# Gated linear attention on one Trainium2 core: the state carried per tile of 128 tokens instead of per chunk of 64

## The chip, the core and the metric

The kernel runs on one core of a Trainium2 chip. A core has a matrix engine (TensorE, in the profile PE, with its weight loads as PEld), a vector engine (VectorE, DVE), an activation engine (ScalarE, ACT), GpSimd (POOL) and SyncE (SP), which issues the loads of the weights. Matrix products are written to eight banks of PSUM, each 128 partitions by 512 floats; DVE and ACT read them from there. The metric is the device time of one execution in microseconds (us); lower is better.

## The reference

The program is a whole stack of layers on 512 tokens of width 1024: a short convolution, two feed-forward layers, dilated attention, a state-space mixer, gated linear attention (GLA) and a final norm. Only the GLA mixer is touched. Cut to what matters (4 heads, keys of 128, values of 512 per head, chunks of 64 tokens, one scan forward and one over the reversed tokens):

```python
lg = jax.nn.log_sigmoid(gates) / 16.0                 # per token, direction, head and key
def step(s, inp):                                     # one chunk of 64 tokens
    qc, kc, vc, gc = inp
    cum = jnp.cumsum(gc, axis=1)
    qg = qc * jnp.exp(cum)
    kg = kc * jnp.exp(-cum)
    att = jnp.where(causal, jnp.einsum('blhk,bshk->bhls', qg, kg), 0.0)
    o = jnp.einsum('bhls,bshv->blhv', att, vc) + jnp.einsum('blhk,bhkv->blhv', qg, s)
    kd = kc * jnp.exp(cum[:, -1:] - cum)
    s = s * jnp.exp(cum[:, -1])[..., None] + jnp.einsum('bshk,bshv->bhkv', kd, vc)
    return s, o
o = gla_scan(q, k, v, lg[:, :, 0]) + rev(gla_scan(rev(q), rev(k), rev(v), rev(lg[:, :, 1])))
o = rmsnorm(o, onorm).reshape(bsz, seq, D_INNER) * jax.nn.silu(z)
return o @ w_out
```

## The kernel before

Every engine has its own program, written out by hand in the order in which it runs; semaphores (`wait_ge`, `then_inc`) join the programs. There is no scheduler.

The big products (projections with weights) are done in three passes of a 32-bit format (`product`: high by high, low by high, high by low part). A unit of weights (128 x 2048) is loaded into `raw`, ACT makes its high part (`unit_high`, line 608), POOL its low part (line 530), and PE uses both. When PE has used up a unit, the next high and low part are made in the same buffer.

In the GLA stage PE alternates between two sorts of work. One is a *piece*, `projected(...)`: 48 products of 128x256 that make half of a unit's columns of the values v (`("v", head, unit, half)`) or of the output gates z. The other is the scan itself, in plain 32-bit products (each shows as two records in the profile). `gla_piece(h, n, e)` says which pieces stand in step n of head h: one per step in heads 0 and 3, two in heads 1 and 2. The banks 0 and 1 take the pieces, the gate logits (`gates`) and the turned outputs (`turned`, heads 2 and 3) in turns; banks 2 and 3 the outputs, banks 4 to 7 scores, turned keys and state increments.

Of one head h:
- `gates(h)`: two products that make the gate logits of both directions (d = 0 forward, 1 backward). ACT makes log-sigmoids of them (`log_gates`), DVE running sums within chunks of 64 (`cumulate`), ACT the exponentials (`gate_factors`), DVE the products with q and k (`factors`, six instructions on 128x512): the decayed q, `diff` (keys decayed to the chunk's end, kd) and `kg`.
- `keys(h)` on PE: eight transposes of kd into banks 6 and 7 (ACT copies them out, `turned_keys`), then the scores, eight products of 128x128 into banks 4 and 5, which hold two chunks of 64 each.
- `attention(h)` on DVE: twelve instructions on 128x128 that mask the scores of both directions (`mF`, `mB`: causal, and zero between the two chunks) and add them into `att`.
- `increments(h, n)` on PE, n = 0..3: for each direction the increments of two chunks, 64 rows of keys by 64 rows of values, each into a bank of its own; in all 14 a head.
- `states(h, n)` on DVE: 14 steps of 128x512 a head, new = decay x old + increment.
- `outs(h, n)` on PE: for each direction the output of one tile of 128 tokens. In n = 0, 1 it begins with `att` times values; each chunk of 64 then adds its decayed q times its state, into 64 partitions of the bank. ACT keeps the outputs of n = 0, 1 (`keep`), DVE adds those of n = 2, 3 to them (`add`), and ACT squares the sums for the norm (`squares`). The mean, root and reciprocal of the norm (`stat`, DVE, ACT, DVE) close the head.

PE's order in a head is `gates(h+1)`, then for each n: `increments`, piece, in n = 3 `keys(h+1)`, second piece, `turned`, `outs`. Ahead of head 0 stand four pieces of the values of head 0, `gates(0)` between the first two, and `keys(0)` behind the last. On DVE `cumulate(h+1)` stands in n = 0, `factors(h+1)` in n = 1, `attention(h+1)` in n = 3. On ACT the wait for `keys` stands in n = 3 behind the value copies and the high part of the next unit; `log_gates(h+2)` stands behind the root of the norm of head h.

Of the kernel before, what the change touches and what calls it, by code (L numbers as in the profile page):

```python
# [6 lines left out]
F32 = mybir.dt.float32  # L7
# [7 lines left out]
P = 128  # L15
SEQ = 512
# [163 lines left out]
def build(nc, A, out, stop=None):  # L180
# [7 lines left out]
    with ExitStack() as ctx:  # L188
# [72 lines left out]
        with scope([("gO", [P, NT * DI], F32)]) as m_go:  # L261
# [4 lines left out]
                          ("mF", [P, P], F32), ("mB", [P, P], F32), ("attF", [P, P], F32), ("attB", [P, P], F32),  # L266
                          ("gdec", [P, 4 * NGC], F32)])
# [45 lines left out]
        def decay(h, d, c):  # L313
            at = 2 * NGC * (h % 2) + NGC * d + c
            return m_gla["gdec"][:, at:at + 1]

        def state(d, c):

            return tile(m_gla["gst"], 3 * d + c % 3)
# [834 lines left out]
        def _(dve):  # L1154
# [371 lines left out]
            if on("gla"):  # L1526
# [4 lines left out]
                chain(dve.tensor_copy(m["mF"][:, :], LE[:, :]))  # L1531
                chain(dve.memset(m["mF"][0:GC, GC:P], 0.0))
                chain(dve.tensor_copy(m["mB"][:, :], GE[:, :]))
                chain(dve.memset(m["mB"][GC:P, 0:GC], 0.0))
# [47 lines left out]

                def attention(h):

                    dve.wait_ge(S("gatt_mm"), h + 1)
                    att = m["att"]
                    for t in range(NT):
                        dve.copy_predicated(m["attF"][:, :], m["mF"][:, :].bitcast(I32), bank[4][:, P * t:P * (t + 1)]).then_inc(S("attF_ready"), 1)
                        chain(dve.copy_predicated(m["attB"][:, :], m["mB"][:, :].bitcast(I32), bank[5][:, P * t:P * (t + 1)]))
# [4 lines left out]
                def states(h, n):  # L1594

                    if n == 0:
                        dve.wait_ge(S("gdec_ready"), 2 * h + 2)
                    for e in range(2 if n < 3 else 1):
                        for d in range(2):
                            op = 4 * n + 2 * e + d  # L1600
                            c = 2 * n + e if d == 0 else NGC - 1 - 2 * n - e
                            old, new = state(d, c), state(d, c - 1 if d else c + 1)
                            inc = bank[4 + 2 * d + c % 2][:, :]
                            dve.wait_ge(S("gu_mm"), 14 * h + (4 * n + 2 * d + e if n < 3 else 12 + d) + 1)
                            if op < 2:
# [33 lines left out]
                def head(h):  # L1639

                    for n in range(NT):
# [4 lines left out]
                        if n == 3 and h < 3:  # L1646
                            attention(h + 1)
# [36 lines left out]
        def _(pe):  # L1684
# [481 lines left out]
            if on("gla"):  # L2166
# [104 lines left out]
                def head(h):  # L2271

                    if h < 3:
                        gates(h + 1)
# [75 lines left out]
```

## Time and profile before

| | |
|---|---|
| median of 3 runs | 2245.17 us (2243.57 to 2246.26) |
| the profiled execution: its own time | 2246.52 us |
| its span in the trace | 2244.8 us |
| PE busy, share of the span | 2152.3 us, 96% |
| DVE, ACT, POOL busy | 43%, 37%, 41% |
| mean granted clock of PE | 0.977 of full speed |

The page gives busy time by engine; a busy PE is not a PE at its peak, so the time is read from the order in time: where one piece of work of PE ends and the next begins, and what ended the wait where there is one. The GLA scan runs from about 1829 us to about 2106 us of the span; ahead of it are the projections of q and k, behind it the last pieces and the output projection.

### The profile page before, as it was taken

How to read it: one execution, taken by the hardware profiler on the slowest of the kernel's cores; microseconds unless marked ns; L12 is line 12 of the kernel's file. 1: busy time of each engine (PE TensorE's matmuls, PEld its weight loads, DVE VectorE, ACT ScalarE, POOL GpSimd, SP SyncE). 2: the span in 40 equal slices, each digit the busy share in tenths (PEclk: the TensorE clock that was granted, in tenths of full speed). 3: DMA queues.
4: the chain of work that ended last, by engine and by line, in shares of the span. 5: the costliest groups of instructions: out<-in, count | busy, mean ns of one | idle time of the engine just before them, and what ended most of it. 6: DMA issues, size and time to landing. Idle time of an engine off the chain costs nothing.

```text
span 2244.8 us, 27334 instructions
## 1 busy us (share of the span) xinstructions
PE 2152.3 (96%) x10885; PEld 1744.7 (78%) x10885; DVE 974.1 (43%) x1435; ACT 828.6 (37%) x1312; POOL 909.4 (41%) x359
## 2 busy tenths in 40 slices
PE   7999999999999989999999999999989989999898
PEld 5878888888777778888888778888868776866676
DVE  3184433423334345333332777766761244452321
ACT  3123222122344342222222555555662154353332
POOL 3444444444423134444441666666654331221232
PEclk9999999999999999999997999999989999999999
DMA  4223332233332122332332211221213321111221
GB/s 152 96 76 104 110 97 94 77 98 107 104 94 76 57 75 94 94 100 89 91 96 62 58 56 57 58 75 57 57 38 94 98 76 38 57 57 38 57 73 59
DMA packets 233292, 176.56 MB, mean 79 GB/s; under 512 B 8531, under 2 KB 230023, under 8 KB 233176
## 3 DMA queue, kind: packets, MB, share of 16 engines
q1 hardware_dynamic: 230048, 174.13, 25.7%
q8 instruction: 85, 1.39, 0.3%
q10 hardware_dynamic: 3128, 0.79, 0.2%
q14 instruction: 31, 0.25, 0.0%
HBM read 172.75 MB, written 2.14 MB: 78 GB/s over the span
## 4 chain that ended last, share of the span: by engine, by line
PE 57%; issue 30%; POOL 8%; DVE 3%; ACT 2%; POOLq 0%; DMA 0%; ACTq 0%; DVEq 0%
PE bank L1690 16%; PE bank L1692 15%; PE bank L1691 15%; POOL wlo L530 7%; PE bank L2063 2%; PE bank L2260 1%; PE bank L2242 1%; PE bank L2111 1%; PE bank L2107 1%; PE bank L2256 1%; PE bank L2077 1%; PE bank L2224 0%; PE bank L2042 0%; PE bank L2268 0%; POOL P L553 0%
## 5 line engine op out<-in xcount | busy, mean ns | idle before, releaser
L530 POOL TENSOR_TENSOR wlo<-raw,whi 128x2048 fp32r<-128x2048 f32 (+1 forms) x168 | 737.7, 4391 | 1233.2 <-ACT whi L608 1233.2
L1690 PE MATMUL bank<-hHi,whi 128*128 128x512 f32 x1408 | 562.3, 399 | 4.0 <-DVE qk L1296 1.5
L1692 PE MATMUL bank<-hHi,wlo 128*128 128x512 f32 x1408 | 549.4, 390 | 0.0
L1691 PE MATMUL bank<-hLo,whi 128*128 128x512 f32 x1408 | 548.9, 390 | 0.0
L608 ACT ACTIVATE whi<-raw 128x2048 fp32r<-128x2048 f32 (+1 forms) x168 | 304.0, 1810 | 474.9 <-PE bank L1692 473.7
L1690 PEld LDWEIGHTS bank<-hHi,whi 128*128 128x128 f32 x1408 | 265.0, 188 | 69.1 <-issue 12.2
L1691 PEld LDWEIGHTS bank<-hLo,whi 128*128 128x128 f32 x1408 | 265.1, 188 | 59.4 <-issue 5.7
L1692 PEld LDWEIGHTS bank<-hHi,wlo 128*128 128x128 f32 x1408 | 264.7, 188 | 56.4
L1690 PE MATMUL bank<-whi,hHi 128*128 128x256 f32 x896 | 260.2, 290 | 5.9 <-ACT lg L1031 3.9
L1691 PE MATMUL bank<-wlo,hHi 128*128 128x256 f32 x896 | 255.9, 286 | 0.0
L1692 PE MATMUL bank<-whi,hLo 128*128 128x256 f32 x896 | 255.7, 285 | 0.0
L1690 PEld LDWEIGHTS bank<-whi,hHi 128*128 128x128 f32 x896 | 174.3, 195 | 24.6 <-issue 18.7
L1691 PEld LDWEIGHTS bank<-wlo,hHi 128*128 128x128 f32 x896 | 174.2, 194 | 0.4 <-issue 0.2
L1692 PEld LDWEIGHTS bank<-whi,hLo 128*128 128x128 f32 x896 | 174.2, 194 | 0.0
L1193 DVE TENSOR_TENSOR xT<-xT,bank 128x512 f32<-128x512 f32 x48 | 33.0, 687 | 312.1 <-PE bank L1692 312.1
L1407 DVE SCALAR_TENSOR_TENSOR xc<-bank,vecT,xc 128x510 f32<-128x510 f32 (+1 forms) x96 | 72.0, 750 | 3.4
L628 ACT ACTIVATE hHi<-xT,vecT 128x512 fp32r<-128x512 f32 x32 | 23.1, 720 | 127.0 <-DVE xT L1193 127.0
L1690 PE MATMUL bank<-f0aHi,whi 128*128 128x512 f32 x176 | 69.5, 395 | 0.0
L1690 PE MATMUL bank<-f1aHi,whi 128*128 128x512 f32 x176 | 69.5, 395 | 0.0
L1692 PE MATMUL bank<-f0aHi,wlo 128*128 128x512 f32 x176 | 69.5, 395 | 0.0
L1692 PE MATMUL bank<-f1aHi,wlo 128*128 128x512 f32 x176 | 69.5, 395 | 0.0
L1691 PE MATMUL bank<-f0aLo,whi 128*128 128x512 f32 x176 | 69.5, 395 | 0.0
(328 smaller groups left out, 3168.9 us busy)
## 6 DMA issues: line engine op xcount, KB each, us to landing
raw<-in_ssd_w_in SPq DMA_DIRECT2D x48, 512.0 KB, 4.8
raw<-in_ffn_w_gate SPq DMA_DIRECT2D x44, 512.0 KB, 4.5
raw<-in_ffn_w_up SPq DMA_DIRECT2D x44, 512.0 KB, 4.8
raw<-in_gla_w_in SPq DMA_DIRECT2D x40, 512.0 KB, 4.5
raw<-in_conv_w_in SPq DMA_DIRECT2D x24, 512.0 KB, 4.4
raw<-in_ffn_w_down SPq DMA_DIRECT2D x32, 384.0 KB, 3.6
raw<-in_attn_w_qkv SPq DMA_DIRECT2D x24, 512.0 KB, 4.4
raw<-in_ffn_w_down SPq DMA_DIRECT2D x32, 320.0 KB, 4.0
```

The costliest lines, as they stand in the source:

```text
L530: pool.tensor_tensor(wlo[s][:, 0:w], raw[s][:, 0:w], whi[s][:, 0:w].bitcast(F32), ALU.subtract).then_inc(w_lo, 1)
L608: act.activation(whi[s][:, 0:w], raw[s][:, 0:w], ACT.Copy).then_inc(w_hi, 1)
L628: act.activation(dst, src, ACT.Copy, scale=scale).then_inc(sem, 1)
L1193: tt(x, x, bank[b][:, :], ALU.add).then_inc(res_done, 1)
L1407: ins = stt3(y[:, to:to + w], u[:, frm:frm + w], tapcol(j, ct), y[:, to:to + w], ALU.mult, ALU.add)
L1690: pe.matmul(dst, hi1, hi2, start=first, stop=False)
L1691: pe.matmul(dst, hi1, lo2, start=False, stop=False)
L1692: return pe.matmul(dst, lo1, hi2, start=False, stop=last)
L2063: ins = pe.matmul(seg_bank(c)[:, :], mat[:, :], rows(n, d), start=(d == 0), stop=(d == 1))
L2077: ins = pe.matmul(bank[4 + step][:, 256 * d:256 * d + 256], bt[:, P * c:P * (c + 1)], xw_buf(step, d), start=True, stop=True)
L2107: pe.matmul(carried_bank(c, d), conv_tile(g, 3)[:, P * c:P * (c + 1)], m["stt"][:, SEQ * step + 256 * d:SEQ * step + 256 * d + 256], start ...
L2111: ins = pe.matmul(intra_bank(c)[:, 64 * h:64 * h + 64], weights(n)[:, P * h:P * (h + 1)], xt[:, 256 * c + 64 * h:256 * c + 64 * h + 64], s ...
```

## The change

The scan steps by tiles of 128 tokens. A tile has two chunks of 64. Within a tile the scores between the later chunk's queries and the earlier chunk's keys come from a second product: the decayed q with the keys kd, which are decayed to the end of their chunk. It is written into the 64x64 corner of the same bank that the first product fills, and the masks are now plain triangles (`LE`, `GE`), so that `mF` and `mB` and the four instructions that made them go. Then `spans` (five DVE instructions a head) carries kd on to the end of the tile and q back to its beginning (each by the other chunk's decay, on half of the columns) and makes the tile's decay `tdec`. Increments, states and outputs go by tiles: six increments, six states and six state products a head, each over 128 rows or columns.

The order is changed too. PE: `scores(h+1)` is a function of its own and stands in n = 2 between the pieces, `keys(h+1)` (the transposes) stays in n = 3 and waits for `spans`; `increments(h, 0)` and `(h, 1)` stand at the head's beginning, `(h, 2)` behind the first piece. Ahead of head 0 `scores(0)` stands before the last piece, `keys(0)` behind it. DVE: `spans(h+1)` and `attention(h+1)` stand in n = 2, ahead of `add(h, 2)`. ACT, POOL and SP keep their order.

```diff
+                def spans(h):
+                    dve.wait_ge(S("gatt_mm"), h + 1)
+                    for d in range(2):
+                        dec = decays(h, d)
+                        for ap, second in ((tile(m["diff"], d), d), (decayed_q(h, d), 1 - d)):
+                            part = half_tiles(ap, second)
+                            tt(part, part, bc(dec[:, 1 - second::2], GC), ALU.mult).then_inc(S("span_ready"), 1)
+                    dec = m["gdec"][:, 2 * NGC * (h % 2):2 * NGC * (h % 2 + 1)]
+                    tt(m["tdec"][:, 2 * NT * (h % 2):2 * NT * (h % 2 + 1)], dec[:, 0::2], dec[:, 1::2], ALU.mult).then_inc(S("span_ready"), 1)
...
                 def attention(h):
+                    if h:
+                        dve.wait_ge(S("go_mm"), 8 * (h - 1) + 4)
                     dve.wait_ge(S("gatt_mm"), h + 1)
...
                 def states(h, n):
-                    for e in range(2 if n < 3 else 1):
-                        for d in range(2):
...
+                    for d in range(2):
+                        t = n if d == 0 else NT - 1 - n
+                        new = state(d, t + 1 if d == 0 else t - 1)
+                        dve.wait_ge(S("gu_mm"), 6 * h + 2 * n + d + 1)
+                        inc = bank[4 + 2 * d + n % 2][:, :]
+                        if n:
+                            ins = stt3(new, state(d, t), tile_decay(h, d, t), inc, ALU.mult, ALU.add)
...
                 def head(h):
                     for n in range(NT):
-                        states(h, n)
+                        if n == 0:
+                            states(h, 0)
+                            states(h, 1)
+                        elif n == 1:
+                            states(h, 2)
...
-                        if n == 3 and h < 3:
+                        if n == 2 and h < 3:
+                            spans(h + 1)
                             attention(h + 1)
...
+                def scores(h):
+                    if h:
+                        pe.wait_ge(S("gla_state"), 6 * h)
+                    else:
+                        pe.wait_ge(S("glT_ready"), 1)
+                    pe.wait_ge(S("g_used"), 6 * h + 6)
+                    for d in range(2):
+                        kg, kd, q = tile(m["kg"], d), tile(m["diff"], d), decayed_q(h, d)
+                        for t in range(NT):
+                            pe.matmul(bank[4 + d][:, P * t:P * (t + 1)], kg[:, P * t:P * (t + 1)], q[:, P * t:P * (t + 1)], start=True, stop=True)
+                        for t in range(NT):
+                            k0, q0 = P * t + GC * d, P * t + GC * (1 - d)
+                            ins = pe.matmul(bank[4 + d][GC * d:GC * (d + 1), q0:q0 + GC], kd[:, k0:k0 + GC], q[:, q0:q0 + GC], start=True, stop=True)
+                    ins.then_inc(S("gatt_mm"), 1)
...
                 def keys(h):
+                    pe.wait_ge(S("span_ready"), 5 * h + 4)
                     for d in range(2):
                         for t in range(NT):
                             ins = pe.transpose(bank[6 + d][:, P * t:P * (t + 1)], m["diff"][:, SEQ * d + P * t:SEQ * d + P * (t + 1)], ident[:, :])
                         ins.then_inc(S("kd_turned"), 1)
...
                 def increments(h, n):
-                    if n:
-                        pe.wait_ge(S("gla_state"), 14 * h + 4 * n)
...
+                    elif n == 2:
+                        pe.wait_ge(S("gla_state"), 6 * h + 2)
                     for d in range(2):
...
+                        t = n if d == 0 else NT - 1 - n
+                        pe.matmul(bank[4 + 2 * d + n % 2][:, :], tile(t32[d], t, P), values(h, t), start=True, stop=True).then_inc(S("gu_mm"), 1)
...
                 def outs(h, n):
...
                         if n < 2:
+                            ins = pe.matmul(out[:, :], m["att"][:, P * t:P * (t + 1)], values(h, t), start=True, stop=n == 0)
+                        if n:
+                            ins = pe.matmul(out[:, :], decayed_q(h, d)[:, P * t:P * (t + 1)], state(d, t), start=n >= 2, stop=True)
                         ins.then_inc(S("go_mm"), 1)
...
                     if h < 3:
                         gates(h + 1)
+                    increments(h, 0)
+                    increments(h, 1)
                     for n in range(NT):
-                        increments(h, n)
                         if gla_piece(h, n, 0):
                             projected(*gla_piece(h, n, 0))
+                        if n == 0:
+                            increments(h, 2)
+                        if n == 2 and h < 3:
+                            scores(h + 1)
                         if n == 3 and h < 3:
                             keys(h + 1)
...
                 projected("v", 0, 1, 0)
+                scores(0)
                 projected("v", 0, 1, 1)
                 keys(0)
```

Ahead of head 0, PE in the kernel before, behind the last piece (`ident,diff` is the transposes of kd, `gO,kg` the scores, `glT,wgf` the gate logits of head 1, `gv0,t32` the increments):

```order
L1692 MATMUL bank1<-whi1,hLo 128x256
L2220 MATMUL bank6<-ident,diff 128x128 x4
L2220 MATMUL bank7<-ident,diff 128x128 x4
L2224 MATMUL bank4<-gO,kg 128x128 x4
L2224 MATMUL bank5<-gO,kg 128x128 x4
L2208 MATMUL bank0<-glT,wgf 128x512
L2208 MATMUL bank1<-glT,wgf 128x512
L2242 MATMUL bank4<-gv0,t32_0 128x512
L2242 MATMUL bank5<-gv0,t32_0 128x512
```

The same place in the change, from the end of the last piece but one (bank 0) to the beginning of the last (bank 1):

```order
L1715 MATMUL bank0<-whi1,hLo 128x256
L2244 MATMUL bank4<-gO,kg 128x128 x4
L2247 MATMUL bank4<-gO,diff 64x64 x4
L2244 MATMUL bank5<-gO,kg 128x128 x4
L2247 MATMUL bank5<-gO,diff 64x64 x4
L1713 MATMUL bank1<-whi1,hHi 128x256
```

The scores have moved ahead of the last piece, with eight small products more; transposes and gate logits stay behind it, and the increments follow those.

DVE in head 0 of the change, in n = 2, from the last of `factors(1)` on (`kg`) to the two adds of the outputs (`gO<-gO,bank2`); twelve instructions of `attention(1)` stand in between, of which three are shown here:

```order
L1587 TENSOR_TENSOR kg<-gQK,kg 128x512
L1596 TENSOR_TENSOR diff<-diff,gdec 128x4x64
L1596 TENSOR_TENSOR gQK<-gQK,gdec 128x4x64
L1596 TENSOR_TENSOR diff<-diff,gdec 128x4x64
L1596 TENSOR_TENSOR gQK<-gQK,gdec 128x4x64
L1598 TENSOR_TENSOR tdec<-gdec 128x8
L1607 COPY_PREDICATED attF<-LE,bank4 128x128
L1608 COPY_PREDICATED attB<-GE,bank5 128x128
L1610 TENSOR_TENSOR att<-attF,attB 128x128
```

Before, the four state steps of n = 2 stood there, then the adds, and `attention(1)` only behind the state steps of n = 3.

## Rows read from the trace of the kernel before

**Rows 1.** Timeline of PE ahead of head 0 (start us, us, engine, line, operation)

```profile
1836.55 1.06 PE L2220 MATMUL bank<-ident,diff 128*128 128x128 f32 x8 [1.68 <-DVE kg L1581]
1837.45 1.95 PE L2224 MATMUL bank<-gO,kg 128*128 128x128 f32 x16
1839.33 1.98 PE L2208 MATMUL bank<-glT,wgf 32*128 32x512 f32 x4
1845.53 3.79 PE L2242 MATMUL bank<-gv,t 64*128 64x512 f32 x8 [4.22 <-issue]
```

**Rows 2.** Timeline of PE in head 0, steps 0 to 3

```profile
1855.19 1.02 PE L2256 MATMUL bank<-gv,att 128*128 128x512 f32 x2
...
1859.20 1.99 PE L2242 MATMUL bank<-gv,t 64*128 64x512 f32 x8
...
1866.97 1.02 PE L2256 MATMUL bank<-gv,att 128*128 128x512 f32 x2
...
1871.00 1.99 PE L2242 MATMUL bank<-gv,t 64*128 64x512 f32 x8
...
1878.86 1.94 PE L2260 MATMUL bank<-gst,gO 128*64 128x512 f32 x8
1880.73 1.13 PE L2242 MATMUL bank<-gv,t 64*128 64x512 f32 x4
```

**Rows 3.** Timeline of PE at the boundary of heads 0 and 1

```profile
1892.26 1.98 PE L2208 MATMUL bank<-glT,wgf 32*128 32x512 f32 x4
1897.96 3.78 PE L2242 MATMUL bank<-gv,t 64*128 64x512 f32 x8 [3.72 <-issue]
1902.32 0.55 PE L1690 MATMUL bank<-whi,hHi 128*128 128x256 f32 x1 [0.57 <-ACT lg L1031]
```

**Rows 4.** Timeline of PE: head 1, its boundary with head 2, beginning and end of head 3

```profile
1933.71 1.02 PE L2256 MATMUL bank<-gv,att 128*128 128x512 f32 x2
...
1970.50 1.98 PE L2208 MATMUL bank<-glT,wgf 32*128 32x512 f32 x4
...
1976.95 0.35 PE L1690 MATMUL bank<-whi,hHi 128*128 128x256 f32 x1 [2.55 <-ACT lg L1031]
...
2050.05 2.35 PE L2242 MATMUL bank<-gv,t 64*128 64x512 f32 x8
...
2103.88 1.94 PE L2260 MATMUL bank<-gst,gQK 128*64 128x512 f32 x8
```

**Rows 5.** Stretches: busy us (x instructions) of PE, PEld, DVE, ACT, POOL; clock; DMA

```profile
1829.00:1836.50 7.50, 5.87 (x49) 5.66 (x48) 7.37 (x8) 3.91 (x10) 1.99 (x1) 1.00 0.45 140
...
1845.50:1849.20 3.70, 3.67 (x8) 1.27 (x8) 0.69 (x1) 1.13 (x2) 0.00 (x0) 0.50 0.53 180
...
1902.30:1907.50 5.20, 5.18 (x24) 5.20 (x25) 2.14 (x4) 5.06 (x5) 0.00 (x0) 0.50 0.00 0
```

**Rows 6.** Timeline of DVE: `attention(1)`, the last of `factors(2)`, the norm of head 1

```profile
1891.04 4.19 DVE L1591 TENSOR_TENSOR att<-attF,attB 128x128 f32<-128x128 f32 x1
...
1942.92 0.68 DVE L1581 TENSOR_TENSOR kg<-gQK,kg 128x512 f32<-128x512 f32 x1
...
1972.63 3.36 DVE L1655 TENSOR_SCALAR stat<-stat 128x4 f32<-128x4 f32 x1 [0.97 <-ACT bank L1070]
```

**Rows 7.** Timeline of POOL: the passes beside the first and last of these

```profile
1890.56 4.52 POOL L530 TENSOR_TENSOR wlo<-raw,whi 128x2048 fp32r<-128x2048 f32 x1 [16.11 <-ACT whi L608]
...
1971.46 4.50 POOL L530 TENSOR_TENSOR wlo<-raw,whi 128x2048 fp32r<-128x2048 f32 x1 [12.66 <-ACT whi L608]
```

**Rows 8.** Timeline of ACT behind the last piece of head 0

```profile
1887.84 0.84 ACT L628 ACTIVATE gv<-bank,rc 128x256 f32<-128x256 f32 x2 [5.55 <-PE bank L1692]
...
1890.37 1.08 ACT L628 ACTIVATE t<-bank 128x512 f32<-128x512 f32 x2
```

**Rows 9.** Groups of DVE by line and shape: a 128x256 product from SBUF

```profile
L1539 DVE TENSOR_TENSOR wglLo<-kg,wglHi 128x256 fp32r<-128x256 f32 x1 | 0.4, 426 | 0.0
```

**Rows 10.** Waits of PE from 1810 to 2150 us: sum, times, longest

```profile
PE bank L2268 <- DVE gO L1627: 13.6, 8, 1.8
```

More of the change, by code:

```diff
@@ L311, in decayed_q, with decays, tile_decay, half_tiles @@
             return m_gla["gO"][:, DI * d + 3 * SEQ:DI * d + 4 * SEQ] if h == 0 else tile(m_gla["gQK"], 2 * (h - 1) + d)
[L313 to L319, printed above, removed]
+        def decays(h, d):
+            at = 2 * NGC * (h % 2) + NGC * d
+            return m_gla["gdec"][:, at:at + NGC]
+        def tile_decay(h, d, t):
+            at = 2 * NT * (h % 2) + NT * d + t
+            return m_gla["tdec"][:, at:at + 1]
+        def half_tiles(ap, second):
+            return v3(ap, NT)[:, :, GC * second:GC * (second + 1)]
+        def state(d, t):
+            return tile(m_gla["gst"], 3 * d + (t - 1 if d == 0 else t))
         def head_out(h, t, at=0, n=SEQ):
@@ L1660, in _ @@
                 factors(0)
+                spans(0)
                 attention(0)
@@ L2221, in keys @@
                         ins.then_inc(S("kd_turned"), 1)
-                    for d in range(2):
-                        for t in range(NT):
-                            ins = pe.matmul(bank[4 + d][:, P * t:P * (t + 1)], m["kg"][:, SEQ * d + P * t:SEQ * d + P * (t + 1)],
-                                            decayed_q(h, d)[:, P * t:P * (t + 1)], start=True, stop=True)
-                    ins.then_inc(S("gatt_mm"), 1)
                 def increments(h, n):
-                    if n:
-                        pe.wait_ge(S("gla_state"), 14 * h + 4 * n)
-                    else:
+                    if n == 0:
                         pe.wait_ge(S("kdt_ready"), 2 * h + 2)
@@ L2237, in increments @@
                             pe.wait_ge(S(f"side{b}"), at + 2)
+                    elif n == 2:
+                        pe.wait_ge(S("gla_state"), 6 * h + 2)
                     for d in range(2):
[L2239 to L2243 removed]
+                        t = n if d == 0 else NT - 1 - n
+                        pe.matmul(bank[4 + 2 * d + n % 2][:, :], tile(t32[d], t, P), values(h, t), start=True, stop=True).then_inc(S("gu_mm"), 1)
                 def outs(h, n):
[L2247 removed]
+                    if n:
+                        pe.wait_ge(S("gla_state"), 6 * h + 2 * n)
                     if n in (1, 2):
@@ L2255, in outs @@
                         if n < 2:
-                            ins = pe.matmul(out[:, :], m["att"][:, P * t:P * (t + 1)], values(h, t), start=True, stop=False, skip_group_check=True)
-                        for r in range(2):
-                            c = 2 * t + r
-                            if c != (0 if d == 0 else NGC - 1):
-                                ins = pe.matmul(out[GC * r:GC * (r + 1), :], decayed_q(h, d)[:, GC * c:GC * (c + 1)], state(d, c),
-                                                start=n >= 2, stop=True, skip_group_check=True)
+                            ins = pe.matmul(out[:, :], m["att"][:, P * t:P * (t + 1)], values(h, t), start=True, stop=n == 0)
+                        if n:
+                            ins = pe.matmul(out[:, :], decayed_q(h, d)[:, P * t:P * (t + 1)], state(d, t), start=n >= 2, stop=True)
                         ins.then_inc(S("go_mm"), 1)
```

39 lines of the change are left out of this document (10 added, 29 removed).

## The prediction

> **What bounds the kernel now.** I read the waits of PE first: over the scan PE is the engine that is waited for, and its own waits are few. Then its order in time, from boundary to boundary of the heads, because a wait there costs twice: the time itself, and a lower clock behind it. Last came DVE, ACT and POOL at the places where PE stood still.
>
> Inside a head PE runs without a gap: in head 0 one piece ends where the scan's products begin, and so on [rows 2]. So there each us of PE work is a us of time. PE stands still at three sorts of places:
> - Ahead of head 0: 1.68 us until `factors(0)` is done on DVE, and 4.22 us before the increments [rows 1]. The second is called "issue"; what the increments wait for there is `att`.
> - At the boundary of heads 0 and 1: 3.72 us for the same reason, then 0.57 us for a bank that ACT has to read [rows 3]. One 128x128 add of `attention(1)` took 4.19 us [rows 6], and POOL's pass over a unit's low part ran from 1890.56 to 1895.08 [rows 7]: the add ended with it. At the boundary of heads 1 and 2 the norm's instruction on 128x4 took 3.36 us beside the pass that ended at 1975.96 [rows 6, 7], and PE waited 2.55 us for ACT's logits, which queue behind it [rows 4].
> - In heads 2 and 3, and in the last pieces: eight waits for the gate product before a turned tile, 1.8 us the longest, 13.6 in all [rows 10].
>
> Behind the first two of these waits the granted clock was 0.50 of full speed, 1.2 GHz, for the whole of 1845.5 to 1849.2 and of 1902.3 to 1907.5 [rows 5]; the four increments took 3.78 us instead of 1.92 [rows 2, 3].
>
> **Units.** A full 128x512 product in 32 bits: two take 1.98 us with ends that overlap by 0.07, so 0.955 each [rows 3]. A piece: from 1861.12 (increments from 1859.20, 1.92 without the overlap) to 1866.97, 5.85 us [rows 2].
>
> **Increments.** Before: four half products in 1.92 us, two of them in 1.06 [rows 2], so a head costs 3 x 1.92 + 1.06 = 6.82. Pairs of half products run side by side, two in the time of one full product. After: 6 x 0.955 = 5.73. Saved: 1.1 a head, which is the half pair that the last step had to itself. The Trainium skill (TensorEngine Tiling (Array Packing), Performance Considerations, When to Use Tiling) advises row tiling for a contraction of 64 or less; it speaks against the change, which gives the tiles up. A reader who counts 14 products at 0.955 as one after another would find 13.4 before and 7.6 saved a head; by the rule, and the trace agrees with its 1.92 for four, only 1.1 is there.
>
> **Outputs.** Before: n = 0 from 1855.19 to 1859.20, 4.01; n = 1 from 1866.97 to 1871.00, 4.03; n = 2 from 1878.86 to 1880.73, 1.87, and n = 3 alike; 11.78 a head [rows 2]. After: 2 + 4 + 2 + 2 full products, 9.55. Saved: 2.2 a head, nearly all in n = 0, where half a product had taken a whole one's time.
>
> **Scores.** Eight of 128x128 take 1.88 us [rows 1], and eight of 64x64 come on top. The trace shows none; each streams and loads half the columns, so eight cost between 0.9 (half) and 1.9 (the same). I take 1.2, nearer to the half. So scores are 3.1 us, four times in all.
>
> **DVE.** Eight state steps a head go. Five instructions of `spans` come: four of 128x256 at 0.43 [rows 9] and a small one, about 1.7 us. Behind the waiting `spans` on DVE are `attention` and `add(h, 2)`, and for the latter ACT's squares and PE's `outs(h, 3)`. From the end of the scores S, DVE needs 1.7, then 3.6 for `attention` (behind the stalled add, which ended at 1895.23, three of its four tiles ran before the increments began at 1897.96: 0.9 each at most [rows 3, 6]), then 1.4 for two adds at the 0.68 of a 128x512 product [rows 6], and ACT 0.6 for the last square, at half the 1.08 of two copies [rows 8]: S + 7.3. PE gets there in head 0 at S + 1.91 + 5.85 + 0.88 = S + 8.6, in heads 1 and 2 a piece later. Hidden. The four mask instructions that go stood under the projections; nothing.
>
> **Ahead of head 0: a loss.** `scores(0)` now stands before the last piece, so this piece no longer covers `factors(0)`. The trace has the piece from about 1829.0 (5.87 busy in the stretch to 1836.5) and the wait until 1836.55 [rows 1, 5]; DVE and ACT do the same up to there. So PE stands still for 7.5 us, then scores 3.1, piece 5.85: 1845.5. Behind 3.7 to 4.2 us of waiting PE ran at 1.2 GHz for 3.7 us and, with a second small wait, for 9.5 [rows 3, 5], which costs half of it, 1.9 to 4.7; I take 2.5 for low clock, and the bounds are 0 and 4.7. The piece ends at T = 1848.0. `spans` and `attention` are done by then (POOL's next pass now comes after the piece). Then a new wait: ACT copies the turned keys only behind the values and the next high part, 3.8 us after the end of a piece (1887.64 to 1891.45 [rows 8]), and PE has only the transposes and gate logits, 2.8 us, to fill it. Increments begin at T + 4.0 = 1852.0 instead of 1845.53: +6.5.
>
> **Head 0** (1845.53 to 1892.26, 46.7 [rows 1, 3]). After: 3.82 + 4 x 5.85 + 1.91 + 9.55 + 3.1 + 0.88 (transposes) = 42.7. -4.1, of which 2 is the low clock of before.
>
> **Head 1** (1892.26 to 1970.50, 78.2 [rows 3, 4]). `att` has been ready since n = 2, so the 3.72 goes. What is late next: the turned keys, T + 3.8 as above, against PE's T + 4.7 (transposes, outs, gate logits): hidden. Then the bank of the first piece, for ACT's logits behind the norm: POOL's pass begins 2.9 us behind the piece (1887.64 to 1890.56 [rows 7, 8]) and lasts 4.5, so it ends 4.6 us behind `outs(0, 3)`; the piece of head 2 began 1.0 after its pass (1975.96 to 1976.95), so this one may at +5.6; PE has gate logits and four increments until +5.7: a tie. After: 1.91 + 3.82 + 8 x 5.85 + 1.91 + 9.55 + 3.1 + 0.88 = 68.0. One new wait: `factors(2)` ended at 1943.60, 9.9 us behind the second piece of n = 1 (1933.71), and the scores come 3.82 + 5.85 = 9.7 behind it [rows 4, 6]: 0.3 with the signal. -9.9.
>
> **Head 2** (1970.50 to 2050.05, 79.6 [rows 4]). -1.1 - 2.2 + 1.2; the logits come at +6.45 as before (POOL's pass again), but PE has two more increments to do meanwhile: -1.9. New wait for `factors(3)`: +0.3. Together -3.7.
>
> **Head 3** (2050.05 to 2105.8, 55.8 [rows 4]). -1.1 - 2.2, and one of its four 1.8 waits is covered by `increments(3, 2)`, which now stand between piece and turned tile: -1.8. Together -5.1.
>
> **Sum.** 6.5 - 4.1 - 9.9 - 3.7 - 5.1 = -16.3. From the profiled execution's 2246.5 that is 2230.2; the median lies 1.35 lower, so I forecast 2229. About 0.2% (4.5 us) is what a measurement here can tell from none.
>
> **Rivals.**
> 1. *The boundary of heads 0 and 1 keeps a wait.* The turned keys or the norm's chain take the place of `att`: for it, ACT's queue there holds copies, high part, keys, squares and root, and the tie above; against it, my two margins are 0 and 0.9. Back come up to 3.7 + 0.6 and half of the 9.5 at 1.2 GHz: +8, 2237.
> 2. *`spans` meets POOL.* The trace has two-operand instructions of DVE end with POOL's pass, 4.19 instead of 0.29 us [rows 6, 7]; if passes fell on `spans(1)`, its chain would end at S + 11.7, 3.1 late in head 0, and with the low clock behind it +7: 2236. Against: a pass starts 2.9 us after every second piece, and the scores come 12.8 after it in head 0 and 13 in the others. The Trainium skill (GPSIMD Engine Reference, Key points) says that GpSimd shares SBUF interfaces with VectorE and contends with instructions of two SBUF inputs, which all five of `spans` are; by it they would all be open to this, and the trace agrees for the add.
> 3. *Slower: the low clock stays.* 7.5 us is the longest stop of PE in the stage, followed by a second of 1.2. Each us at 1.2 GHz costs half a us; 2.5 is counted. Without it the change gains 18.8, so from 37 us of low clock on it is slower. If all to the end of head 0 ran so, about 55 us: +27 - 19 = +9, 2254. Against: no low stretch here was longer than 9.5 us.
> 4. *No change.* Rival 1 and 2 together, with 4.7 for the clock: -16.3 + 8 + 7 + 2 = +1, about 2246.
>
> **Chances.** Forecast 0.73, its own range 2224 to 2235 (scores 0.9 to 1.9: -1 to +3; clock ahead of head 0: -2.5 to +2; low clock in head 3 that may go: -3). Rival 1 0.09, rival 2 0.06, rival 3 0.05, rival 4 0.07. The range of 2222 to 2238 takes in rivals 1 and 2. Faster by over 0.2% is below 2240.7: 0.73 + 0.09 + 0.06 = 0.88; within 0.07; slower 0.05.
>
> **What the profile after would show.** A wait of PE of about 7.5 us for `factors(0)` before the scores, clock 0.50 behind it, increments of head 0 at 1850 to 1855; no "issue" wait over 1 us before the increments of head 1, and no 0.50 there; two full products in 1.9 for each pair of increments; the boundary of heads 1 and 2 still with ACT's logits; seven waits for the gate product instead of eight; the last outs of head 3 at about 2089. I am wrong if PE waits before `scores(1)` to `(3)` or the transposes by more than 1 us, or if full products take longer than 0.955.

## The result, and the profile after

The change takes 2225.22 us (median of 4 runs, 2224.36 to 2225.48); beside it the kernel before took 2245.48 (2243.57 to 2246.26). The ratio is 0.991, with an interval of 0.9893 to 0.9928: faster by 20.3 us or 0.9%. The forecast was 2229, 16.3 less. The span went from 2244.8 to 2223.8, by 21.0.

The waits of PE after the change, from 1810 to 2130 us (sum, times, longest):

```profile
PE bank L2293 <- DVE gO L1644: 11.8, 7, 1.8
PE bank L2244 <- DVE kg L1587: 8.1, 2, 7.4
PE bank L1713 <- ACT gO L1086: 5.5, 4, 2.0
PE bank L1713 <- ACT lg L1041: 1.8, 2, 1.0
...
PE bank L2270 <- ACT t L638: 0.9, 1, 0.9
```

Seven waits for the gate product stand where eight were [rows 10]. The unnamed waits before the increments, 4.22 and 3.72 [rows 1, 3], are gone; in their place is one of 7.4 before the scores of head 0. The wait for a bank that ACT's copy of a turned tile frees (`ACT gO`) was not among the waits I had counted on growing; in the kernel before it was this:

```profile
PE bank L1690 <- ACT gO L1076: 3.1, 2, 2.0
```

PE's order in time after the change, the places in the order of the prediction (L2244 and L2247 are the scores, L2255 the transposes, L2231 the gate logits, L2270 the increments, L2284 and L2286 the products of `att` and of the state, L1713 the first product of a piece):

```profile
1836.09 2.05 PE L2244 MATMUL bank<-gO,kg 128*128 128x128 f32 x8 [7.39 <-DVE kg L1587]
...
1851.88 5.40 PE L2270 MATMUL bank<-gv,t 128*128 128x512 f32 x8 [0.92 <-ACT t L638]
...
1872.03 1.02 PE L2284 MATMUL bank<-gv,att 128*128 128x512 f32 x2
1872.89 1.02 PE L2286 MATMUL bank<-gst,gO 128*128 128x512 f32 x2
1873.75 1.02 PE L2284 MATMUL bank<-gv,att 128*128 128x512 f32 x2
...
1882.19 0.68 PE L2247 MATMUL bank<-gQK,diff 128*64 128x64 f32 x8
1882.80 1.16 PE L2244 MATMUL bank<-gQK,kg 128*128 128x128 f32 x8
...
1894.75 1.98 PE L2231 MATMUL bank<-glT,wgf 32*128 32x512 f32 x4
1896.66 3.70 PE L2270 MATMUL bank<-gv,t 128*128 128x512 f32 x8
...
1937.06 1.13 PE L2244 MATMUL bank<-gQK,kg 128*128 128x128 f32 x8 [0.74 <-DVE kg L1587]
...
1962.18 1.98 PE L2231 MATMUL bank<-glT,wgf 32*128 32x512 f32 x4
...
1968.78 0.36 PE L1713 MATMUL bank<-whi,hHi 128*128 128x256 f32 x1 [0.99 <-ACT lg L1041]
...
1985.63 0.36 PE L1713 MATMUL bank<-whi,hHi 128*128 128x256 f32 x1 [1.24 <-ACT gO L1086]
...
2036.50 3.48 PE L2286 MATMUL bank<-gst,gQK 128*128 128x512 f32 x4
...
2039.78 3.73 PE L2270 MATMUL bank<-gv,t 128*128 128x512 f32 x8
```

Stretches after the change, columns as in [rows 5]:

```profile
1836.00:1842.20 6.20, 6.11 (x33) 5.47 (x33) 0.00 (x0) 0.00 (x0) 0.00 (x0) 0.51 0.00 0
1842.20:1848.00 5.80, 5.80 (x49) 5.80 (x49) 4.59 (x17) 0.00 (x0) 0.00 (x0) 1.00 0.00 0
1851.90:1856.70 4.80, 4.80 (x8) 2.02 (x9) 1.52 (x3) 4.65 (x6) 3.55 (x1) 0.64 0.06 7
2036.50:2044.00 7.50, 7.50 (x20) 3.53 (x19) 2.49 (x6) 4.88 (x9) 4.52 (x1) 0.77 0.16 36
2039.80:2084.40 44.60, 39.07 (x241) 30.69 (x240) 10.10 (x20) 16.80 (x28) 7.08 (x3) 1.00 0.17 48
```

And in the kernel before the stretches that answer to the last two of these (the end of head 2, and head 3), and ten microseconds of head 3:

```profile
2046.90:2054.40 7.50, 7.50 (x34) 3.60 (x34) 2.76 (x6) 5.05 (x9) 4.53 (x1) 0.77 0.16 40
2050.05:2105.75 55.70, 48.45 (x275) 31.08 (x273) 16.23 (x28) 16.88 (x27) 7.77 (x3) 0.93 0.13 39
2070.00:2080.00 10.00, 8.19 (x36) 4.18 (x36) 0.87 (x2) 3.92 (x5) 4.51 (x1) 0.83 0.00 0
```

Three things are to be seen here. The 7.39 us of waiting are followed by 6.2 at a granted clock of 0.51, that is 1.2 GHz; the piece behind them has 1.00 again. Head 3, where before a part ran at the low clock, has 1.00 nearly throughout. And the end of head 2 has 0.77 over 7.5 us in both kernels, so that nothing of the difference lies there.

From boundary to boundary (gate logits to gate logits, for head 0 from its first increments, for head 3 from its first increments to the piece behind its outputs):

| | before | after | difference | forecast |
|---|---|---|---|---|
| first increments of head 0 at | 1845.53 | 1851.88 | +6.35 | +6.5 |
| head 0 | 46.73 | 42.87 | -3.9 | -4.1 |
| head 1 | 78.24 | 67.43 | -10.8 | -9.9 |
| head 2 | 79.55 | 77.60 | -2.0 | -3.7 |
| head 3 | 55.70 | 44.62 | -11.1 | -5.1 |

The column sums to -21.4 (-21.0 in the span).

### The profile page after: what moved, and what is told of

Read it like the earlier page. It is cut to its first block, busy times and chain, and to the rows that moved or that the text cites. A ratio compares the mean times of both kernels' runs of the same rounds, so it can differ in the third digit from the quotient of the medians.

```text
span 2223.8 us, 27149 instructions
## 1 busy us (share of the span) xinstructions
PE 2133.3 (96%) x10821; PEld 1750.6 (79%) x10821; DVE 952.9 (43%) x1419; ACT 827.2 (37%) x1312; POOL 908.8 (41%) x359
## 4 chain that ended last, share of the span: by engine, by line
PE 56%; issue 30%; POOL 9%; DVE 3%; ACT 2%; POOLq 0%; DMA 0%; ACTq 0%; DVEq 0%
PE bank L1713 16%; PE bank L1714 16%; PE bank L1715 16%; POOL wlo L540 7%; PE bank L2086 2%; PE bank L2134 1%; PE bank L2270 1%; PE bank L2286 1%; PE bank L2130 1%; PE bank L2100 1%; PE bank L2284 0%; PE bank L2244 0%; ACT whi L618 0%; DVE kg L1587 0%; PE bank L2065 0%
## 5 line engine op out<-in xcount | busy, mean ns | idle before, releaser
L1713 PE MATMUL bank<-hHi,whi 128*128 128x512 f32 x1408 | 562.1, 399 | 3.9 <-DVE qk L1306 1.5
L1713 PEld LDWEIGHTS bank<-hHi,whi 128*128 128x128 f32 x1408 | 264.8, 188 | 69.0 <-issue 12.0
L1713 PE MATMUL bank<-whi,hHi 128*128 128x256 f32 x896 | 263.9, 295 | 6.3 <-ACT gO L1086 4.4
L1713 PEld LDWEIGHTS bank<-whi,hHi 128*128 128x128 f32 x896 | 173.1, 193 | 16.9 <-issue 12.3
L1713 PE MATMUL bank<-f0aHi,whi 128*128 128x512 f32 x176 | 69.5, 395 | 0.0
L1713 PE MATMUL bank<-f1aHi,whi 128*128 128x512 f32 x176 | 69.5, 395 | 0.0
```

The source lines that it names most:

```text
L1713: pe.matmul(dst, hi1, hi2, start=first, stop=False)
```

## Experiments

Each was timed beside the kernel before, which took 2244.97, 2245.36 and 2245.26. Unless something else is said, an edit stands against the change, and a difference is against its 2225.2.

### Scores and spans back in step 3

```diff
-                        if n == 2 and h < 3:
+                        if n == 3 and h < 3:
                             spans(h + 1)
                             attention(h + 1)
...
-                        if n == 2 and h < 3:
-                            scores(h + 1)
                         if n == 3 and h < 3:
+                            scores(h + 1)
                             keys(h + 1)
```

> The change with its order in n = 2 undone: scores(h+1), spans(h+1) and attention(h+1) stand in n = 3 again, on PE right ahead of the transposes; the matrix work and the part ahead of head 0 are unchanged. Theory (the early scores take the wait before the increments of head 1 away, and keep spans out of POOL's way): about 2236, 11 us slower than the change. In head 0 the first instruction of spans meets POOL's pass (2.9 us behind the piece, 4.5 long), so PE waits some 6 us before the transposes and runs at a low clock behind it (2.5); in heads 1 and 2 it waits 1.8 for spans each, and the 0.7 wait for factors(2) goes. Rival (the order is worth nothing, the gain is the smaller matrix work): 2224 to 2227, with waits elsewhere shorter by as much.

It took 2234.19 (2231.26 to 2235.52), ratio 0.9949 (0.9935 to 0.9962): 9 us more than the change. PE's waits for `spans` in it, DVE's first `spans` of head 1, and POOL's pass beside it:

```profile
PE bank L2255 <- DVE gQK L1596: 8.4, 3, 5.4
```

```profile
1890.80 4.29 DVE L1596 TENSOR_TENSOR diff<-diff,gdec 128x256 f32<-128x256 f32 x1 [8.25 <-PE bank L2247]
1895.02 0.41 DVE L1596 TENSOR_TENSOR gQK<-gQK,gdec 128x256 f32<-128x256 f32 x1
```

```profile
1890.32 4.50 POOL L540 TENSOR_TENSOR wlo<-raw,whi 128x2048 fp32r<-128x2048 f32 x1 [11.84 <-ACT whi L618]
```

Without the earlier place of the scores, 9 of the 20 us are gone. What takes most of them is the mechanism of rival 2: an instruction of 0.41 us on DVE takes 4.29 and ends 0.3 behind POOL's pass. PE waits 5.4 us for it, and the low clock behind that (0.60 from 1896.10 to 1903.70) costs 3.0 more. The other two waits, 1.5 each, are `spans` at its usual 0.42 an instruction, with nothing on PE to cover it. Together that is 11.4; on the other side the 0.7 for `factors(2)` goes, and the increments of head 0 begin 1.3 earlier, in a part that the edit leaves as it was.

### Scores of head 0 behind the last piece again

```diff
                 projected("v", 0, 1, 0)
-                scores(0)
                 projected("v", 0, 1, 1)
+                scores(0)
                 keys(0)
```

> The change with scores(0) behind the last piece ahead of head 0 instead of before it. Theory (the order ahead of head 0 loses 6 us, because the piece no longer covers factors(0)): the 7.4 us wait becomes 1.6, but spans(0) then meets POOL's pass of that piece and the transposes wait for it, so that only part comes back: increments of head 0 about 3.9 us earlier, 2220 to 2222. Rival (the loss there is only the low clock behind the wait): 2 us, 2223. Second rival (the pass costs spans and attention as much as the piece covers): no change, 2225.

2222.71 (2221.86 to 2225.81), ratio 0.9904 (0.9889 to 0.9919): 2.5 less. The wait of 7.4 is 1.68 here, but the transposes wait for `spans` in its place:

```profile
1842.80 1.97 PE L2255 MATMUL bank<-ident,diff 128*128 128x128 f32 x8 [4.00 <-DVE gO L1596]
1844.69 3.78 PE L2231 MATMUL bank<-glT,wgf 32*128 32x512 f32 x4
```

Both rows are at the low clock (1.04 and 1.98 at full). The first of `spans` took 2.90 us here, to 1841.73, and POOL's pass over the next unit had run to 1841.45. The change's move ahead of head 0 is a loss, as forecast, but undoing it gives back only 2.5 of the 6.35. In the trace the increments of head 0 begin 3.5 earlier (1848.40); the runs scatter over 4 us, so the 2.5 is a rough figure.

### The high part of the third value unit later on ACT

```diff
-                value_piece(0, 0, 1)
+                value_piece(0, 0, 1, False)
                 for d in range(2):
                     gate_factors(0, d)
+                unit_high(UNIT_OF["v", 0, 0] + 2)
```

(`False` leaves the high part out of the piece; POOL's pass follows the high part.)

> The change with one instruction of ACT moved: the high part of the third unit of values, and with it POOL's pass, comes behind the exponentials of head 0 instead of ahead of them. Theory (POOL's pass at 1826 holds the second running sum of cumulate(0), 5.6 us instead of 1.2): factors(0) is done 4.4 us earlier, PE's wait before scores(0) falls from 7.4 to about 3.0 and the low clock behind it is shorter, 2219 to 2221. Rival (the sum is slow by itself, or ACT is late instead): 2224 to 2226.

2216.04 (2215.56 to 2216.49), ratio 0.987 (0.9855 to 0.9885): 9.2 less, more than I expected. Scores, in it:

```profile
1830.68 1.13 PE L2245 MATMUL bank<-gO,kg 128*128 128x128 f32 x8 [1.51 <-DVE kg L1588]
```

What I had missed is a running sum on DVE. In the change, and then here:

```profile
1826.01 5.60 DVE L1576 TENSOR_TENSOR_SCAN kg<-acc,lg 128x512 f32<-128x512 f32 x1
```

```profile
1824.98 1.22 DVE L1577 TENSOR_TENSOR_SCAN kg<-acc,lg 128x512 f32<-128x512 f32 x1
```

In the change POOL's pass ran from 1825.71 to 1830.53 beside it; here it begins only at 1831.34. So 4.4 us of the 7.39 were the running sum held by POOL. The wait is 5.9 shorter, and the scores take 3.4 instead of 6.1, since the clock stays at 1.00. Not all of the 9.2 is due to the pass: DVE's chain also began 1.0 earlier here (1821.86 instead of 1822.88), as it did by 1.2 with the late scores, which leave this part as it was; and the end of head 2 has the full clock here, the lack of which cost the change some 1.7.

### The wait filled

```diff
                 projected("v", 0, 1, 0)
+                for _ in range(7):
+                    pe.matmul(bank[7][:, :], ident[:, :], xT[:, 0:SEQ], start=True, stop=True)
                 scores(0)
```

> The change with seven full products more, about 6 us, in PE's 7.4 us wait ahead of scores(0); they write a bank that nothing reads before it is overwritten. Theory (the low clock of 1836.0 to 1842.2, granted clock 0.51, comes from the wait): the clock stays at 1.00, scores(0) take 3.0 instead of 6.1 us, about 3 us faster than the change, 2222. Rival (the clock falls for another reason, or the products delay the scores): 2225 to 2226.

2222.39 (2221.15 to 2222.71), ratio 0.9898 (0.9883 to 0.9913): 2.8 less, though PE has seven products more (their bank is overwritten by the transposes) and the scores begin at 1836.16, as in the change.

```profile
1836.00:1842.00 6.00, 5.84 (x52) 5.50 (x53) 2.31 (x10) 0.00 (x0) 0.00 (x0) 1.00 0.00 0
```

Where the change had 0.51 the clock is 1.00. With the same `factors(0)` on DVE, this is the price of the clock by itself: 2.8, against the 2.5 in my sum.

### State products in halves

```diff
...
-                            ins = pe.matmul(out[:, :], decayed_q(h, d)[:, P * t:P * (t + 1)], state(d, t), start=n >= 2, stop=True)
+                            for r in range(2):
+                                c = 2 * t + r
+                                ins = pe.matmul(out[GC * r:GC * (r + 1), :], decayed_q(h, d)[:, GC * c:GC * (c + 1)], state(d, t), start=n >= 2, stop=True, skip_group_check=True)
```

> The change with each state product of outs split in two of 64 columns, as the kernel before had them; the state is the same for both, so the result is unchanged. Theory (a full product costs 0.86 us in a row of full products, and the step between full and half products costs about 0.1 because the next weights are not loaded ahead across it; the prediction took 0.955): 24 products in pairs and 32 such steps, about 3 us slower, 2228. Rival (a pair costs as much as a full product, and the 4 us by which the forecast was too high lie elsewhere): 2225.

2229.41 (2226.46 to 2229.65), ratio 0.9925 (0.9912 to 0.9939): 4.2 more. Outputs of step 1, head 0, in it:

```profile
1872.54 1.02 PE L2284 MATMUL bank<-gv,att 128*128 128x512 f32 x2
1873.49 1.08 PE L2288 MATMUL bank<-gst,gO 128*64 128x512 f32 x4
1874.50 1.12 PE L2284 MATMUL bank<-gv,att 128*128 128x512 f32 x2
1875.56 1.08 PE L2288 MATMUL bank<-gst,gO 128*64 128x512 f32 x4
```

From start to start 0.95, 1.01, 1.06; the change has 0.86 and 0.86 for full products in a row. The weight loads show where it goes. In the kernel before, and then in the change, the same step of head 0:

```profile
1867.92 0.20 PEld L2260 LDWEIGHTS bank<-gst,gO 128*64 128x64 f32 x4 [0.76 <-issue]
1868.93 0.30 PEld L2256 LDWEIGHTS bank<-gv,att 128*128 128x128 f32 x2 [0.81 <-issue]
```

```profile
1872.46 0.19 PEld L2286 LDWEIGHTS bank<-gst,gO 128*128 128x128 f32 x1 [0.24 <-issue]
1872.89 0.19 PEld L2286 LDWEIGHTS bank<-gst,gO 128*128 128x128 f32 x1 [0.24 <-issue]
```

Between full products the loads come every 0.43 us, so each runs beside the product before it. At a change between full and half-array products the first load begins about 0.8 us behind the load before it, with the end of the product ahead, and lies open: 0.1 to 0.2 us per change. In the GLA stage of the kernel before, each full product stood beside half ones or came with 32 rows, so that no row of that stage shows its price alone.

The runs scatter from 2226.46 to 2229.65, so the 4.2 is known to some 3 us. In the profiled one the low clock has moved as well: it is gone from the end of head 2 and has come back in head 3 (below).

### Increments and states step by step

```diff
-                    increments(h, 0)
-                    increments(h, 1)
                     for n in range(NT):
+                        if n < 3:
+                            increments(h, n)
...
-                        if n == 0:
-                            increments(h, 2)
```

(DVE's `states` likewise.)

> The change with its increments and states back in steps: increments(h, n) at the beginning of step n = 0, 1, 2 instead of two at the head's beginning and one behind the first piece. The matrix work is the same. Theory (the early pair fills PE's waits for ACT's logits at the head boundaries, the third covers a gate wait in head 3): about 1.7 us lost at each of the boundaries 0 to 1 and 1 to 2 and 1.7 in head 3, of which up to 2.4 come back in head 2, where an increment ahead of a piece covers the two new waits of 1.24 for the turned tiles' bank: 2226 to 2230. Rival (no effect of the increments' place): 2225.

2226.70 (2225.55 to 2228.38), ratio 0.9917 (0.9904 to 0.9931): 1.5 more. Eight gate waits (13.6) instead of seven (11.8), and 5.3 us in three waits for ACT's logits instead of 1.8 in two. With 1.2 less for `ACT gO`, 0.7 less for `factors` and 0.2 more for DVE's states that is 3.6 us of waits more, of which 1.5 appears in the time. Most of the other 2.1 is the clock at the end of head 2, 0.77 over 7.5 us in the change and here:

```profile
2037.50:2045.50 8.00, 6.19 (x32) 4.26 (x32) 4.23 (x7) 6.55 (x11) 4.55 (x1) 1.00 0.00 0
```

In the sum this placement had 1.8 in head 3 and some 1.9 in head 2; it is worth 3.6 of waits, and 1.5 of time.

### The passes at the ends of the heads later, in the change and in the kernel before

```diff
                     piece = gla_piece(h, n, e)
+                    now = n < 3 or h == 3
                     if piece and piece[0] == "v":
-                        value_piece(*piece[1:])
+                        value_piece(*piece[1:], now)
...
                         log_gates(h + 1)
+                    if h:
+                        unit_high(UNIT_OF[(gla_piece(h - 1, 3, 1) or gla_piece(h - 1, 3, 0))[:3]] + 2)
```

The high part behind a head's last piece, and with it POOL's pass, comes behind the logits of the next but one head. First on top of the kernel with the later high part:

> The change with ACT's high part moved behind the exponentials of head 0, and at the end of heads 0, 1 and 2 behind the logits of the head after next, so that POOL's passes no longer lie beside cumulate(0) and beside the norms at the head boundaries. Theory (these passes hold two-operand and one-operand instructions of DVE): 4 to 6 us as in the experiment on the high part alone, and the 0.99 and 0.8 us waits for ACT's logits at the boundaries go: 2217 to 2220. Rival (the moved passes meet factors or states later and cost as much): 2221 to 2225.

2213.58 (2212.96 to 2215.47), ratio 0.9862 (0.9847 to 0.9877): 2.5 less than without. Then in the kernel before, which keeps its chunks of 64:

> The kernel before with ACT's high part at the end of heads 0, 1 and 2 moved behind the logits, so that POOL's pass no longer lies beside attention(1) and beside the norm of head 1. Theory (the 3.72 us wait at the boundary of heads 0 and 1 and the 2.55 us wait at the next are POOL's pass holding DVE, not the order of the work): both go, with the low clock behind the first, 8 to 10 us faster than before, 2235 to 2237; then nearly half of the change's 20 us was to be had without the tiles. Rival (the waits are the chain attention, adds, norm, logits itself): 1 to 3 us, 2242 to 2244.

2236.93 (2233.59 to 2237.70), ratio 0.9961 (0.9947 to 0.9974): 8.4 less than before. PE at the boundary of heads 0 and 1 in it, and DVE's instruction of the norm there:

```profile
1892.57 1.98 PE L2211 MATMUL bank<-glT,wgf 32*128 32x512 f32 x4
1894.48 1.99 PE L2245 MATMUL bank<-gv,t 64*128 64x512 f32 x8
...
1898.73 0.35 PE L1693 MATMUL bank<-whi,hHi 128*128 128x256 f32 x1 [2.26 <-ACT lg L1032]
```

```profile
1896.52 0.17 DVE L1658 TENSOR_SCALAR stat<-stat 128x4 f32<-128x4 f32 x1 [0.81 <-ACT bank L1071]
```

The wait of 3.72 [rows 3] is gone, and the four increments take 1.99 instead of 3.78; the wait for ACT's logits behind them has grown from 0.57 to 2.26. So what held the increments there was POOL's pass on DVE, while half of the waiting at this boundary belongs to the chain of norm and logits. 8.4 us, two fifths of what the change gains, could be had without it. In the change, with the other high part already later, the same move gives only 2.5: the early scores and the moved passes are two ways around the same stall, and their gains do not add up.

The norm's 128x4 instruction takes 0.17 us with POOL still, 3.36 beside a pass in the kernel before [rows 6], and in the change this, beside a pass that ended at 1899.50:

```profile
1897.13 2.39 DVE L1677 TENSOR_SCALAR stat<-stat 128x4 f32<-128x4 f32 x1 [1.58 <-ACT bank L1080]
```

The Trainium skill (GPSIMD Engine Reference, Key points) names instructions of two SBUF inputs and those in a 2-port mode as the ones that contend with GpSimd; the runs agree for the add, `spans` and the running sum.

### Keys first, and outputs ahead of the turned tiles

On top of the kernel with the moved passes, ACT copies the turned keys of head 0 before it makes the next high part:

```diff
-                value_piece(0, 1, 1)
+                value_piece(0, 1, 1, False)
...
                         log_gates(h + 1)
...
+                    else:
+                        unit_high(UNIT_OF["v", 0, 1] + 2)
```

> The kernel with the moved high parts, and beside that the high part of head 0's second value piece stands behind the log gates of head 1 on ACT, so that ACT copies the turned keys of head 0 before it. My theory: the 0.92 us that the increments of head 0 wait for those keys goes, and with it part of the low clock there (the products at 1851.90 to 1856.70 were granted 0.64): 1 to 2.8 us, about 2211. Rival: the wait is covered or comes back at the next copy of ACT, and the time stays at 2213.5.

2211.07 (2210.97 to 2216.48), ratio 0.9857 (0.9842 to 0.9872): 2.5 less than the kernel with the moved passes. The wait of 0.92 is gone, and the first increments of head 0 have the full clock, where the change had 0.64:

```profile
1842.40:1845.60 3.20, 3.20 (x10) 1.52 (x9) 1.60 (x3) 2.97 (x5) 0.00 (x0) 1.00 0.02 5
```

On top of it, PE's order where a turned tile waited for the gate:

```diff
-                        if h >= 2:
+                        behind = h == 3 or n % 2
+                        if h >= 2 and not behind:
                             turned(h - 2, n)
                         outs(h, n)
+                        if h >= 2 and behind:
+                            turned(h - 2, n)
```

> The kernel with the keys first, and on PE the attention and state products of a tile stand ahead of the turned tile of an earlier step wherever that one waited for VectorE's gate (all tiles of head 3, every second tile of head 2). My theory: five of the seven gate waits of 1.8 us are covered by products of 1.7 us that are ready: about 8 less, 2203. Rival: the products ahead need a bank that the turned tile would have freed, or the gate comes later by as much, and the time stays at 2211.

2204.26 (2202.04 to 2205.53), ratio 0.9818 (0.9804 to 0.9831): 6.8 less again, the fastest of all and 41 us below the kernel before. Its waits:

```profile
PE bank L1719 <- ACT gO L1087: 5.7, 4, 2.0
PE bank L2299 <- DVE gO L1650: 2.7, 2, 1.4
...
```

The gate waits fell from 11.8 to 2.7 and the bank waits stayed (5.5 and 5.7): the rival, that the products ahead wait for a bank instead or that the gate comes later by as much, is out.

## Why the prediction was right, and where its sizes were off

**Ahead of head 0.** Forecast +6.5, measured +6.35. The wait came as counted (7.39 for 7.5), and so did the clock behind it (filled, the wait costs 2.8 less; 2.5 was in the sum). The second wait, for the turned keys, was 0.92 for 1.2. I took the length of the chain on DVE as given; that 4.4 us of it were POOL's pass came out only with the third experiment. The trace of the kernel before had the same row:

```profile
1826.41 5.65 DVE L1570 TENSOR_TENSOR_SCAN kg<-acc,lg 128x512 f32<-128x512 f32 x1
```

There a pass ran from 1826.11 to 1830.99. Part of the 4.22 [rows 1] was POOL's too: beside the pass that ended at 1842.65, the first add of `att` took 2.83 us from 1839.97 on, instead of 0.29.

**Head 0.** Forecast -4.1, measured -3.9, and that these agree is luck. The full products were 1.5 cheaper than counted (below), and the first increments ran at 0.64 of the clock behind the wait of 0.92, 5.40 for 3.70, which I had at the full clock.

**Head 1.** Forecast -9.9, measured -10.8. The 3.72 went. The tie for the first piece's bank at the boundary of heads 0 and 1 cost no wait that the trace lists; at the next boundary ACT's logits cost 0.99. (The other of the two `ACT lg` waits, 0.8, stands ahead of head 0, as it did before.) `stat` did meet POOL's pass (2.39 us), but the two increments more on PE covered it. `factors(2)` cost 0.74 where 0.3 was counted.

**The term that was mis-sized: a full product.** I took 0.955, from the gate logits with their 32 rows, for the 16 full products of a head. In a row of full products it is 0.86: 1.5 less a head, 6 over four heads. The price was to be had from the kernel before, in its state-space mixer, where two full products of the same shape follow each other:

```profile
1271.51 1.02 PE L2063 MATMUL bank<-Rm,GT 128*128 128x512 f32 x2
1272.37 1.02 PE L2063 MATMUL bank<-Rm,LT 128*128 128x512 f32 x2
```

My own figures for the increments had it as well: four half products in 1.92 and two in 1.06 leave 0.86 for a pair, and 0.2 for the change of form. The Trainium skill (TensorEngine Tiling (Array Packing), Performance Considerations, When to Use Tiling) advises tiles for a contraction of 64. For the increments the trace agrees: a pair of halves adds 0.86, as one full product of the same work does, so tiles cost them only the change of form. For outputs, where full and half products alternated, that change came with every product, and the section puts no price on it. The small products were right: four of 64x64 in 0.61, eight in 1.2.

**Head 2.** Forecast -3.7, measured -2.0. Two waits of 1.24 for ACT's copy of a turned tile are new, 2.5 that the forecast had at nothing. The outputs between the turned tile and the next piece have become shorter and the increments have gone from there, while ACT makes the copy only behind the high part of the next unit (1983.00 to 1984.91, the copy from 1985.37). With the increments back in their steps one of the two waits is gone, the one with increments ahead of its piece. The cheaper products take 1.5 of the 2.5 back; 0.7 of the miss stays unplaced. The 0.77 at the end of head 2 costs some 1.7 us in both kernels, so it is no part of the miss. The same stretch has 0.77 to 0.79 in four of the twelve traces (the kernel before, the change, the scores of head 0 put back, the wait filled) and 1.00 in the other eight; why is open.

**Head 3.** Forecast -5.1, measured -11.1. The granted clock of this stretch is 0.93 before and 1.00 after: 0.07 of 55.7, or 3.9 us, of which the prediction held 3 as a possibility in its range and none in its sum. Of the 2.1 that are left beyond the forecast, 1.5 is the cheaper full product. The last outputs came at 2083.08, where I had named about 2089. Why the clock no longer falls there is open. With halved state products one stretch at 0.85 came back (2067.90 to 2077.90), which speaks for the mix of products; but with the scores late, where head 3 has the change's own products, there is one at 0.86 too (2082.70 to 2092.70). In all, the three traces with halved state products (the kernel before, the same with moved passes, and this one) have 0.93 to 0.96 in head 3, and of the nine with full ones only the late scores fall below 1.00.

**Rivals.** That a wait stays at the boundary of heads 0 and 1 fell with the rows at 1894.75 and 1896.66. `spans` did not meet POOL (`spans(1)` ran at 0.42 a piece from 1884.61), but the late scores show its price: 8.4, 5.4 of waiting and 3.0 of low clock, where I had set 7. (The add of its row was held 3.9 us, which makes the chain end at S + 11.2 and not S + 11.7.) The low clock stayed for 6.2 us behind the long wait and, at 0.64, for 4.8 behind the short one, not for 37, so the slower case did not come.

Misses in both directions met in part: 6 for the products and 3.9 for head 3 on one side; on the other 2.5 for the bank waits and 1.7 for the low clock in the first increments of head 0. That the median came within 4 us of the forecast owes something to luck. The bounds that I named for my own range add up to 2222.5 and 2234, not to 2224 and 2235; the result lies in both.

What the experiments take back one at a time is 9 for the place of the scores, 4.2 for whole state products, 1.5 for the place of the increments and -2.5 for the order ahead of head 0: 12.2 of the 20.3. Increments over 128 rows were not put back by themselves, and the clock of head 3 is open, so that these two are the rest is not shown.

## What to carry to other kernels

Look for the long passes of GpSimd in the trace before blaming the order of a stalled chain on VectorE: two moves of ACT's high parts gave up to 11.6 us on top of the 20.3 of the new algorithm, for a few lines each. Where PE bounds the time, put products that are ready ahead of one that waits: 11.8 us of waits for the gate became 2.7, and 6.8 of it appeared in the time. Price an operation from a row in which it stands beside its own kind, because the change from one kind to another has a cost of its own; if the stage at hand has no such row, look for one in another stage.

## What the runs showed of the hardware that I had not expected

- A change between full products and products on half of the array leaves a weight load open, 0.1 to 0.2 us each time (0.86 against 0.95 to 1.06 from start to start).
- Beside a pass of POOL of 4.5 to 4.8 us, a running sum over 128x512 took 5.60 us instead of 1.22, a product of 128x256 4.29 instead of 0.41, and an instruction on 128x4 up to 3.36 instead of 0.17. Where the running sum was already under way as the pass began (late scores: from 1824.79, the pass from 1825.97), it took 1.22, and the instruction behind it 5.06.
- Seven products that nobody needs, put into a wait of 7.4 us, made the kernel 2.8 us faster: behind the wait PE ran at 0.51 of its clock, and behind the filled wait at 1.00.
